# Down projections of the first feed-forward part: two blocks behind the gates instead of one

**Profiler page.** The page is one execution under the profiler, slowest core; times in us unless marked ns, Lnnn a source line. Parts: engine busy times, 40 slices in busy tenths (PEclk is TensorE's granted clock), DMA queues, the critical chain, the costliest instruction groups (busy, mean ns, idle before and its releaser), DMA issues.

```text
span 481.9 us, 9007 instructions; the slowest of 8 cores (478.9 to 481.9 us)
## 1 busy us (share of the span) xinstructions
PE 463.4 (96%) x3638; PEld 439.6 (91%) x3638; DVE 228.3 (47%) x676; ACT 164.0 (34%) x368; POOL 38.2 (8%) x79
## 2 busy tenths in 40 slices
PE   1999999999999999999999999999999999999997
PEld 1999997776798999999999999999999999999996
DVE  2279877777422422332233412445251565656553
ACT  4349443654242311111111331311232434434341
POOL 4000000000103930000000200000041000000000
PEclk9999999999999999999999999999999999999999
DMA  7899520412099999999999999999898699940001
GB/s 222 253 333 333 201 110 22 147 56 88 0 292 324 340 340 341 346 343 341 318 339 339 351 346 342 345 326 354 271 297 279 235 311 322 339 173 1 1 2 44
DMA packets 18042, 117.71 MB, mean 244 GB/s; under 512 B 2128, under 2 KB 2384, under 8 KB 4688
## 3 DMA queue, kind: packets, MB, share of 16 engines
q1 hardware_dynamic: 17280, 115.49, 71.2%
q10 hardware_dynamic: 720, 1.64, 1.1%
HBM read 116.59 MB, written 0.52 MB: 243 GB/s over the span
## 4 chain that ended last, share of the span: by engine, by line
PE 89%; DVE 4%; ACT 3%; DMA 2%; issue 1%; SPq 0%; DVEq 0%
PE ps L498 48%; PE ps L503 17%; PE ps L751 8%; PE ps L840 6%; PE ps L715 3%; DMA ring<-wstream 2%; DVE acc L1188 1%; PE ps L588 1%; PE ps L700 1%; PE ps L611 1%; PE ps L805 1%; PE ps L622 1%; DVE wl L1149 0%; DVE hn L1333 0%; ACT wh L903 0%
## 5 line engine op out<-in xcount | busy, mean ns | idle before, releaser
L498 PE MATMUL ps<-hn,ring 128*128 128x130 f32 (+2 forms) x1920 | 226.1, 275 | 1.5 <-issue 0.9
L498 PEld LDWEIGHTS ps<-hn,ring 128*128 128x128 f32 x1920 | 221.7, 191 | 4.0 <-issue 1.2
L1084 ACT ACTIVATE tC<-tG,par 128x132 f32<-128x132 f32 (+1 forms) x44 | 21.8, 497 | 120.5 <-DVE tG L1347 120.4
L1346 DVE TENSOR_TENSOR tG<-ps,rstdN 128x130 f32<-128x130 f32 (+1 forms) x44 | 12.9, 293 | 77.2 <-PE ps L498 77.1
L751 PE MATMUL ps<-hid,ring 128*128 128x130 f32 x352 | 42.8, 275 | 0.9 <-DVE hid L1377 0.9
L751 PEld LDWEIGHTS ps<-hid,ring 128*128 128x128 f32 x352 | 41.0, 191 | 1.1 <-issue 1.1
L1188 DVE SCALAR_TENSOR_TENSOR acc<-a,par,acc 128x132 f32<-128x132 f32 x120 | 33.7, 350 | 0.3 <-ACT acc L928 0.3
L498 PE MATMUL ps<-hf,ring 128*128 128x162 f32 (+1 forms) x128 | 20.3, 323 | 10.8 <-DMA ring<-wstream 10.8
L467 POOL TENSOR_TENSOR ssum<-ssum,sq 128x130 f32<-128x130 f32 (+1 forms) x21 | 13.3, 635 | 209.8 <-ACT sq L1067 209.0
L498 PEld LDWEIGHTS ps<-hf,ring 128*128 128x128 f32 x128 | 19.8, 214 | 10.8 <-DMA ring<-wstream 10.8
L840 PE MATMUL ps<-u,ring 128*128 128x130 f32 x256 | 28.8, 275 | 0.0
(11 more groups left out here) (197 smaller groups left out, 566.0 us busy)
## 6 DMA issues: line engine op xcount, KB each, us to landing
ring<-wstream SPq DMA_DIRECT2D x102, 1024.0 KB, 17.4
xr<-xo SPq DMA_DIRECT2D x4, 608.0 KB, 13.8
bm<-bias ACTq DMA_DIRECT2D x5, 320.0 KB, 3.1
ringk<-wstream SPq DMA_DIRECT2D x1, 1024.0 KB, 19.1
ringv<-wstream SPq DMA_DIRECT2D x1, 1024.0 KB, 21.7
bm<-bias SPq DMA_DIRECT2D x3, 320.0 KB, 19.1
xgg<-xg SPq DMA_DIRECT2D x1, 652.0 KB, 5.3
wspr<-wsp SPq DMA_DIRECT2D x1, 512.0 KB, 3.5
```

Source lines behind the costliest of these rows:

```text
L498: mm = pe.matmul(out, weights(n, half, k), src[:, k, c0:c1], start=k == 0, stop=k == KB - 1)
L1084: act.activation(tC[:, b % 2, 0:n + 2], tG[:, b % 2, 2:n + 4], ACT.Identity, scale=col(dw + 2), bias=col(dw + 3)).then_inc(g_tap2, 1)
```

**Old kernel.**

| what | value |
|---|---|
| median of 3 runs (lowest, highest) | 483.45 us (483.21, 483.67) |
| the profiled execution's own time, slowest core's span | 483.66 us, 481.9 us |
| spans of the 8 cores | 478.9 to 481.9 us |
| granted TensorE clock | 0.999 to 1.000 of full speed on every core |
| TensorE busy (matmul) | 463.4 us, 96% of the span |
| VectorE, ScalarE, GpSimd busy | 47%, 34%, 8% |
| DMA | 117.71 MB, mean 244 GB/s |
| chain that ended last, by engine | PE 89%, DVE 4%, ACT 3%, DMA 2%, issue 1% |

**Task.**

```python
D_MODEL = 1024; SEQ = 1024; D_FF = 2816; FFN_TAPS = 3

def conv_ffn(h, w_gate, w_up, dw_w, dw_b, w_down):
    g = causal_dwconv(h @ w_gate, dw_w, dw_b)
    return (jax.nn.silu(g) * (h @ w_up)) @ w_down

# in reference(), for every layer, behind its mixer
h = rms_norm(x, ffn_norm_g[layer])
x = x + conv_ffn(h, w_gate[layer], w_up[layer], ffn_dw_w[layer], ffn_dw_b[layer], w_down[layer])
```

**Change tried.** TensorE's order becomes gate and up of block b, then down of block b - 2; the down projections of the last two blocks follow the loop. `hid` gets three places instead of two, so that it is moved to the memory of `hidh`, which only the second feed-forward part uses, and VectorE waits for the down projection of three blocks before. `ffn_tiles` gives the place of each product in TensorE's order, which the waits count by; it is adapted to the new order. The order of the weights in the stream stays.

```diff
 def ffn_tiles(t0, b):
-    g = t0 + (3 * b - 1 if b else 0)
-    return g, g + 1, t0 + (3 * b + 4 if b < FB - 1 else 3 * FB - 1)
+    g = t0 + (3 * b - 2 if b > 1 else 2 * b)
+    return g, g + 1, t0 + (3 * b + 6 if b < FB - 2 else 2 * FB + b)
@@
-        hid = at("hid", r_f + 24 * (MIX + 4), [P, 2, OUT])
+        hid = at("hid", r_hidh, [P, 3, OUT])
@@ down(b)
-                        mm = pe.matmul(down_bank(m), weights(pair, b % 2, m), hid[:, b % 2, :], start=b == 0 and m % 3 == 0, stop=last)
+                        mm = pe.matmul(down_bank(m), weights(pair, b % 2, m), hid[:, b % 3, :], start=b == 0 and m % 3 == 0, stop=last)
@@ the loop over blocks, TensorE
-                    if b:
-                        down(b - 1)
+                    if b >= 2:
+                        down(b - 2)
+                down(FB - 2)
                 down(FB - 1)
@@ the loop over blocks, VectorE
-                if b >= 2:
-                    dve.wait_ge(w_used, ffn_tiles(T_FFN0, b - 2)[2] + 1)
-                dve.tensor_tensor(hid[:, b % 2, :], U, C, ALU.mult).then_inc(hid_done, 1)
+                if b >= 3:
+                    dve.wait_ge(w_used, ffn_tiles(T_FFN0, b - 3)[2] + 1)
+                dve.tensor_tensor(hid[:, b % 3, :], U, C, ALU.mult).then_inc(hid_done, 1)
```

**Predicted.** The prediction took TensorE to set the pace where the change acts and behind the part; filling the hole of about 1.1 us gave 483.45 - 1.1 = 482.35 us, predicted as 482.4 us, range 481.9 to 483.2.

**Outcome.** The kernel needs nearly the same time, 0.20% less.

The changed kernel took 482.62 us (median of 15 runs) against 483.67 us of the kernel before in as many runs. The ratio is 0.9980 with a 95% interval of 0.9972 to 0.9988, so about 1.0 us of 483.7 is gained (0.6 to 1.4). The profiled execution took 482.66 us, with spans of 478.6 to 480.8 us and a granted clock of 0.999 to 1.000 on every core.

A forecast was written before the change was run, and what follows sets the result against it.

The forecast's parts named there:

- the hole: First feed-forward part, before block 0's down projection: next group began at 162.12 instead of 161.04 us, 1.08 us to gain.
- the second term: First down group took 1.87 us to the next start where half of 3.58 is 1.79; with it at most 1.16 us.
- The sum: Whole kernel: 483.45 - 1.1 = 482.35 us, forecast as 482.4 us.
- The moved products have what they need: Gate and up of block 2: banks read out in time, weights landed by about 150 us, ahead of 161.04 us.
- The rival, bursts of loads: Down weights freed two products later; bursty transfers, one late landing costs some 2 us: 484.4 us; chance of slower 0.06.
- The 2 us that the prediction put on a late landing: Wait of some 2 us for one late weight transfer; with the gain of 1.1 it gives 484.4 us.
- The end of the part gains nothing: End of the first feed-forward part: the last hid was not waited for before either, so no gain there.
- The gain reaches the end of the kernel: Behind the part all is bound by TensorE, so the shift of 1.1 us should reach the end.
- faster: Outcome for the whole kernel's time, given a chance of 0.48.
- within 0.2%: Outcome of a kernel time within 0.2% of before, chance 0.46; its bound was 482.48 us.
- the bound of 0.97 us: Edge between faster and within 0.2% for the kernel time, at 482.48 us, right beside the sum of 482.35 us.

**Why the prediction was right.**

**The cause.** One wait at the start of the part is all that the change removed. Before it, TensorE stood idle for 0.91 us at the down projection of block 0, because VectorE's product for it (`hid`) comes behind the root of the norm: the root was made at 158.41 us, the gate of block 1 having begun at 157.46, and `hid` was there at 161.97. With gate and up of block 2 put ahead of that down projection, the wait is gone, and the stretch from the gate of block 1 to the next part fell from 115.90 to 114.74 us. With only this first down projection held back, and all others one block behind as before, the stretch was 114.74 us as well, and the kernel stood at 0.9981 of the time before (0.9970 to 0.9993). With the three places for `hid` alone, in the old order, the wait of 0.91 us and the 115.89 us of the stretch stayed, on every core.

**The size.** The prediction took 1.08 us for the hole (start to start) and at most 1.16 us with the slow first down projection behind it. The trace shows 1.16 us, so the second term was real: that first projection now takes 1.78 us to the next start, not 1.87. The idle time that the profile shows, 0.91 us, is less than the hole, because the last products ahead of it show 0.17 us more (3.75 us) than they take to the next start when work follows at once (3.58 us). The sum used 1.1 us and forecast 482.4 us; measured were 482.62 us against 483.67 us, 1.05 us apart by the medians. The forecast was about 0.25 us low mainly because it started from 483.45 us, the median of 3 runs, where 15 runs gave 483.67.

**The moved products have what they need.** It was argued that the PSUM banks for the gate and up products of block 2 are read out in time and that their weights have landed. Each bank was read 1.5 us before the product that needs it, and TensorE has no wait for a transfer in the part, on any core. The rival, bursts of loads because down weights are freed later, cost nothing: no transfer was late for TensorE. Over slices of 12 us the weights moved at 314 to 345 GB/s in the part (318 to 351 before), which would not show shorter bursts. The 2 us that the prediction put on a late landing came from no measurement and was not tested.

**The end of the part gains nothing.** That holds too: the last `hid` had not been waited for before either, and with only the first down projection held back, so that all later ones stood one block behind again, the stretch was the same 114.74 us.

**The gain reaches the end of the kernel.** From the next part's first product to the end of the span it took 208.5 us before and after, and TensorE's other waits of over 0.5 us are those of before. The chances were split between "faster" and "within 0.2%", since the bound of 0.97 us lay beside the sum. The measured ratio, 0.9980 within 0.9972 to 0.9988, lies on that bound: on which side of it the result falls is chance.

**What lay outside the prediction: what the slack insures against.** It sized a wait of 0.91 us and said nothing of a longer one. With two products added to VectorE so that the first `hid` came 2.07 us later, the new order did not change at all (stretch 114.74 us, ratio to the kernel before 0.9978). In the old order, with the longer of the two products alone, the wait was 2.17 us and the kernel took about 486.2 us, 3.3 us longer for 1.26 us more of waiting: on one or two cores TensorE's clock fell right behind the pause, which cost 1.7 us more on the core that was measured. With both products the wait was 2.98 us and the kernel took 510.5 us or more; a core that kept its clock lost 2.06 us, one whose clock fell right behind the pause 5.05 us, and four ran at a clock of 0.81 for over 125 us, for a reason that stays open. None of this was at work in the measured change, as behind the pause of 0.91 us the clock stayed at 1.0 on every core of the profiled execution.

**What to carry to other kernels.**

Where a pipeline starts behind a serial chain (a norm's root here), look at the first consumer alone: one more block of independent products ahead of it fills the hole, and a longer lag in the steady blocks adds nothing if nothing waits there (114.74 us with it and without it). Size the gain by start-to-start distances against the later pace and not by the idle time alone (1.16 us against 0.91 us here). And before calling a slack worthless, ask what a late input would do without it: here two more microseconds of lateness cost nothing with it and 2 us without it on the cores that kept their clock, 5 us on those whose clock fell right behind the pause.

**What the runs showed of the hardware.**

**Behind a pause of 2 to 3 us the clock fell, on some cores.** The pauses are those of TensorE at the first down projection in the old order; the two longer ones come from work added to VectorE ahead of the first `hid`. Behind a pause of 0.91 us the granted clock stayed at 1.0 on all eight cores. Behind one of 2.17 us, cores 0 and 4 took 3.42 and 3.51 us for the first down projection where the others took 1.86 to 1.87 us; behind one of 2.98 us, cores 2 and 7 had clocks of 0.50 and 0.52 from 165 to 170 us, which is the 1.2 GHz level of the two. On these four cores TensorE had been busy without a break from 155 us to the pause, which began at about 161. The fall cost 1.7 us in the one case (118.82 against 117.15 us of stretch) and 3.0 us in the other (120.95 against 117.96). The other cores, with the same pause to 0.02 us, kept their clock right behind it. In both executions the two cores that fell are those on which the part had begun latest: the gate of block 1 began at 157.12 to 157.34 us there and at 156.63 us or earlier on the other twelve. Two traces don't show whether that is the reason. On all four the clock was back at 0.98 or more from 170 to 175 us. The Trainium skill, page "TensorE: Matmul & The Clock Gate", section "Part 1: The HAM clock gate", says that the array falls to 1.2 GHz when TensorE has been idle and comes back once it works; the level and the return agree with the trace here.

**A third value, 0.81.** In the profiled execution with the pause of 2.98 us cores 0, 1, 4 and 5 ran at a granted clock of 0.81 from about 175 us to beyond 300 us, which added 20 us to the stretch on core 0 (138.00 us from the gate of block 1 to the next part, against 117.96 us on core 3). The same section of the Trainium skill tells of a limiter that holds a whole die at 13/16 (0.8125) of the clock once a third core of it runs dense matmuls. The value agrees. That a whole die is held does not: cores 2 and 3 of the same die stood at 1.00 from 175 us on, and so did cores 6 and 7 beside cores 4 and 5. And the kernel before ran on eight cores at 0.999 to 1.000 with TensorE busy 96% of the span. What set it off here stays open.
